# Layer 2's Strassen products: scaling, joins, key lows and half a gate tile in another order

### What is the reference?

```python
def swa_project(h, w_in):
    z = h @ w_in                         # queries, keys, values, gate
    ...
    return q, k, v, gate

def swa_sample_attention(q, k, v, buf_k, buf_v, sinks, past_len):
    kk = jnp.concatenate([buf_k, k], axis=1)     # kept keys, then the new one
    vv = jnp.concatenate([buf_v, v], axis=1)
    ...
    sc = jnp.einsum('btkgd,bskd->bkgts', q, kk).astype(jnp.float32) * SWA_SCALE
    p = sink_softmax(sc, valid, sinks).astype(v.dtype)
    o = jnp.einsum('bkgts,bskd->btkgd', p, vv)
    return o.reshape(b, t, SWA_Q), kk[:, t:], vv[:, t:]
```

### Which lines change?

The scaling of the fourth plain gate tile (`scale(3)`), and with it two weight sums of the first pair, come ahead of the low part of t3 on DVE. In the last pair the low part of the first key comes behind the last four joins and scalings instead of in the middle of them, followed by that of the second key. The first half of `job(4)` is multiplied ahead of the samples' first scores, in place of its first quarter; the later parts move up by one. The load of `kst` gets a semaphore of its own, so that its reader no longer waits for `vs`, too; the reader of `vs` counts 32 for 48. `key_low` gets a wait on its own earlier writes.

```diff
--- before.py
+++ after.py
@@ -2269,7 +2269,7 @@
     p1_kept, joined = late_sem("f_p1_kept"), late_sem("f_joined")
     q_out = [sem(f"f_q_out{u}") for u in range(2)]
     gate_out = [sem(f"f_gate_out{u}") for u in range(2)]
-    tail_out = sem("f_tail_out")
+    tail_out, kst_in = sem("f_tail_out"), sem("f_kst_in")
     first_f = 2 * N_OUT
     STD = (0, 1, 2, 3, 6, 7)
     n_tiles = first_f + len(STD) + 2
@@ -2467,7 +2467,7 @@
         load(first_f + 4)
         load(first_f + 5)
         sp.wait_ge(p_done, N_PROD * last_pair + ORDER.index("p4") + 1)
-        nc.sync.dma_start(g.kst[:], a["state_kT"]).then_inc(g.state_in, 16)
+        nc.sync.dma_start(g.kst[:], a["state_kT"]).then_inc(kst_in, 16)
         nc.sync.dma_start(g.vs[:], a["state_v"]).then_inc(g.state_in, 16)
         nc.sync.dma_start(g.sinks[:], a["sinks"]).then_inc(sinks_in, 16)
         sp.wait_ge(joined, len(JOINS) * len(PAIRS))
@@ -2681,7 +2681,7 @@
         act.wait_ge(joined, join_no(last_pair, "c22_scaled"))
         key_tail(1)
         act.wait_ge(k_kept, 4)
-        act.wait_ge(g.state_in, 32)
+        act.wait_ge(kst_in, 16)
         for j in range(2):
             nc.scalar.activation(g.kst[:, :, j, P - 1:P].rearrange("p b o -> p (b o)"), g.k_tail[:, j, P:P + DEC],
                                  ACT.Copy).then_inc(k_kept, 1)
@@ -2906,6 +2906,8 @@
                                                op1=ALU.subtract).then_inc(q_lo, 1)
 
         def key_low(j):
+            if j:
+                dve.wait_ge(k_lo, 4 * j)
             for ab in range(2):
                 r, other = slice(ab * 64, ab * 64 + 64), slice(64 - ab * 64, 128 - ab * 64)
                 dve.wait_ge(k_hi, 2 * j + ab + 1)
@@ -2970,7 +2972,8 @@
             weight_sums(p + 1, (3,))
             done("p4")
             add(c21, u2[:], "p4")
-            result_low(PAIRS[p][0])
+            if p < last_pair:
+                result_low(PAIRS[p][0])
             done("p7")
             add(c22, c22, "p7")
             made_here("c22")
@@ -2987,11 +2990,13 @@
         t_low(2)
         scale(2)
         weight_sums(0, (1, 2))
-        t_low(1), t_low(4), t_low(3)
+        t_low(1), t_low(4)
         scale(3)
         weight_sums(0, (4, 3))
+        t_low(3)
         for p in range(len(PAIRS)):
             join(p)
+        result_low(PAIRS[last_pair][0])
         result_low(PAIRS[last_pair][1])
         dve.wait_ge(sinks_in, 16)
         nc.vector.tensor_scalar(g.nsinks[:], g.sinks[:], -1.0, None, ALU.mult).then_inc(negated, 1)
@@ -3145,9 +3150,11 @@
         for q in range(n_products):
             product(q)
         queries_kept(pe)
+        job(4, range(0, 2))
         for part_no in range(4):
             own = range(2 * part_no, 2 * part_no + 2)
-            job(4, own)
+            if part_no < 3:
+                job(4, range(2 * part_no + 2, 2 * part_no + 4))
             if part_no == 0:
                 pe.wait_ge(joined, join_no(last_pair, "u3"))
                 pe.wait_ge(k_kept, 6)
@@ -3873,7 +3880,7 @@
         pe.wait_ge(p_copied, 1)
 
     def mix(pe, own):
-        pe.wait_ge(g.state_in, 48)
+        pe.wait_ge(g.state_in, 32)
         for b in own:
             for gp in range(2):
                 c = b * H + gp * 8
```

### What does the profiler show before the change?

One profiled execution on the slowest core, in us unless ns is written; L12 is line 12 of the kernel. 1 busy time (PEld: TensorE's weight loads), 2 busy tenths in 40 slices (PEclk: granted clock), 3 DMA queues, 4 the chain that ended last, 5 costly groups with the idle time before them and its releaser, 6 DMA issues.

```text
span 1559.6 us, 28930 instructions
## 1 busy us (share of the span) xinstructions
PE 1527.4 (98%) x10940; PEld 1433.9 (92%) x10940; DVE 969.9 (62%) x1804; ACT 661.4 (42%) x1410; POOL 630.5 (40%) x697
## 2 busy tenths in 40 slices
PE   8999999999999999999999999999999998999998
PEld 8999999999999999999998668999999998977897
DVE  7966456776776767675766564003587897189414
ACT  7533223444444444444444443012264343389421
POOL 2644324233433333333332533550224555089622
PEclk9999999999999999999999999999999999999999
DMA  4233312111111111111125977669822335354233
GB/s 178 96 108 105 118 57 82 45 47 50 48 42 55 45 46 57 45 48 41 48 69 181 337 278 255 210 210 326 299 106 105 139 139 199 123 147 133 84 136 123
DMA packets 107980, 193.34 MB, mean 124 GB/s; under 512 B 10450, under 2 KB 70499, under 8 KB 107555
## 3 DMA queue, kind: packets, MB, share of 16 engines
q1 hardware_dynamic: 96260, 153.98, 29.5%
q10 hardware_dynamic: 6208, 21.26, 3.6%
q0 software_dynamic: 5376, 16.26, 2.8%
HBM read 137.36 MB, written 56.18 MB: 124 GB/s over the span
## 4 chain that ended last, share of the span: by engine, by line
PE 89%; DVE 4%; ACT 1%; issue 1%; DMA 1%; POOL 1%; SPq 0%; DVEq 0%; ACTq 0%
PE ps L3011 11%; PE ps L1375 9%; PE ps L3126 7%; PE ps L1445 7%; PE ps L892 7%; PE ps L809 6%; PE ps L3275 4%; PE ps L1427 4%; PE ps L1388 3%; PE ps L1381 3%; PE ps L1410 2%; PE ps L1411 2%; PE ps L1412 2%; PE ps L1413 2%; PE ps L1414 2%; PE ps L129 2%
## 5 line engine op out<-in xcount | busy, mean ns | idle before, releaser
L1070 POOL TENSOR_SCALAR b_prob<-b_prob,b_share 128x896 f32<-128x896 f32 (+7 forms) x128 | 97.3, 763 | 299.3 <-DVE b_share L1290 298.2
L1166 ACT ACTIVATE b_pth<-ps 128x512 fp32r<-128x512 f32 (+1 forms) x160 | 86.2, 555 | 88.9 <-PE ps L1427 80.4
L1158 ACT ACTIVATE b_prob<-ps,b_least 128x896 f32<-128x896 f32 (+7 forms) x128 | 95.0, 744 | 58.1 <-DVE b_least L1282 57.8
L1282 DVE CUSTOM_DVE_ANT_0 ps<-ps,b_mask 128x896 f32<-128x896 f32 (+7 forms) x128 | 97.4, 761 | 29.4 <-PE ps L1414 27.8
L1295 DVE TENSOR_TENSOR b_ptl<-ps,b_pth 128x512 fp32r<-128x512 f32 (+1 forms) x160 | 99.1, 632 | 20.7 <-ACT b_pth L1166 19.8
L1375 PE MATMUL ps<-cqh,b_w_hi 128*128 128x344 f32 x300 | 97.2, 324 | 0.3 <-DVE b_ql L1220 0.3
L1375 PE MATMUL ps<-cql,b_w_hi 128*128 128x344 f32 x300 | 96.2, 321 | 0.0
L1375 PE MATMUL ps<-cqh,b_w_lo 128*128 128x344 f32 x300 | 95.9, 320 | 0.0
L1445 PE MATMUL ps<-b_pth,b_vh 128*128 128x256 f32 x320 | 91.4, 286 | 2.0 <-DVE b_ov L1306 1.8
L1445 PE MATMUL ps<-b_pth,b_vl 128*128 128x256 f32 x320 | 89.6, 280 | 0.0
L1445 PE MATMUL ps<-b_ptl,b_vh 128*128 128x256 f32 x320 | 89.4, 279 | 0.0
(11 more groups left out here) (465 smaller groups left out, 5044.7 us busy)
## 6 DMA issues: line engine op xcount, KB each, us to landing
w_raw_d<-in_w_tiles SPq DMA_DIRECT2D x26, 512.0 KB, 4.3
c_pages<-in_cache_pages SPq DMA_DIRECT2D x80, 160.0 KB, 3.7
gate_scratch<-a_stage ACTq DMA_DIRECT2D x16, 512.0 KB, 2.6
o_scratch<-b_ov POOLq DMA_DIRECT2D x64, 128.0 KB, 2.6
q_scratch<-f_qst ACTq DMA_DIRECT2D x16, 512.0 KB, 3.5
s_q<-q_scratch SPq DMA_DIRECT2D x32, 256.0 KB, 4.1
b_gate<-gate_scratch SPq DMA_DIRECT2D x60, 128.0 KB, 2.7
c_pages<-in_cache_pages POOLq DMA_DIRECT2D x48, 160.0 KB, 4.2
```

Source lines behind the costliest of these rows:

```text
L1070: nc.gpsimd.tensor_scalar(prob[:, n % 4, 0:keys], prob[:, n % 4, 0:keys], share[:, n % 4:n % 4 + 1], 1.0, ALU.mult, ALU.mult).then_inc(nor ...
L1282: nc.vector.tensor_tensor_reduce(scores_of(n, t), scores_of(n, t), mask_of(t), 1.0, FAR, ALU.add, ALU.min, least[:, n % 4:n % 4 + 1]).then ...
```

### How long did it take before?

| what | value |
|---|---|
| median of 3 runs | 1564.21 us (1563.59 to 1564.97) |
| profiled execution, own time | 1561.36 us |
| profiled execution, span of its trace | 1559.6 us |
| PE busy | 1527.4 us, 98% of the span |
| PE's weight loads busy | 1433.9 us, 92% |
| DVE busy | 969.9 us, 62% |
| ACT busy | 661.4 us, 42% |
| POOL busy | 630.5 us, 40% |
| chain that ended last, share of PE | 89% |
| mean granted PE clock | 0.997 |

### What did the forecast say?

PE was taken to set the time, busy nearly throughout. Gains of 1.9 + 4.9 + 3.0 = 9.8 us, of which 9.4 was kept, gave 1554.8 us, between 1552.0 and 1559.5, with a 0.92 chance of faster.

### Faster or slower?

Change in run time: -0.62%.

The changed kernel takes 1553.82 us (median of five runs, 1551.49 to 1555.24) where the kernel before takes 1564.11 us (five runs): ratio 0.9938, with a 95% interval from 0.9928 to 0.9949. That is about 9.7 us less by the ratio and 10.3 by the two medians, clear of the noise though well under one per cent.

The account below looks back on a forecast made before the run.

Parts of the forecast that it names:

- The first gap: PE's idle time ahead of product p6 in layer 2's projection; nearly all of its 1.9 us were to go.
- the delayed token low: DVE's 3.0 us token low, now behind the fourth gate's scaling; claimed not needed before p7, several products later.
- The second gap: PE's idle time ahead of the samples' first scores, waiting for kept keys; all 4.9 us were to go.
- The clock term: Behind the wait for kept keys, 7 us at a granted clock of 0.56; about 3 us to come back.
- The keys were expected near 1306: Ahead of the samples' first scores: join after p7 at about 1303, then scaling and ACT's copies, keys ready near 1306.
- The sum of 9.8 us: Total gain claimed in layer 2's projection: 1.9 + 4.9 + 3.0 us, of which 9.4 was kept.
- The credit for covering the wait: Ahead of the samples' first scores, half a gate tile gives PE about 5.7 us of work, so it does not wait.
- "DVE has room": Behind the last joins, DVE was to fit the delayed key lows while PE multiplies the rest of the gate tile; no size.
- The way to the other side: Key lows slowed beside POOL delay gate scaling and softmax; PE idles at turned probabilities, clock falls, near 1565 us; no separate chance.

### Why was the prediction right?

The main cause of the outcome is that PE no longer waits for the kept keys, and that wait came from the order on DVE at the end of the last pair. Before the change, about 6 us of key lows stood ahead of the joins that the samples' scores wait for; PE idled 4.94 us there and then worked at half its clock for about 6 us. Now the stretch from the gate tile to the first value tile takes 8.16 us less, out of 10.3 in all. With DVE's order alone changed (scaling and key lows moved, all else as before) the kernel took 1556.48 us, 7.6 less than before; 3.1 of them come with the scaling moved alone (1560.99 us), the rest with the key lows. In the changed kernel with only the first key's low part put back among the joins, the keys were again complete 8.0 us behind the start of the gate tile (2.6 with the joins first), and a wait of 2.3 us returned although half a gate tile stands ahead of it.

Point by point:

- The first gap was said to be worth nearly all of the 1.9 us that PE idled ahead of p6, because the scaling would end about 2.2 us earlier. It measured 2.15 us over the pairs, both in the changed kernel and with the scaling moved alone, and the scaling ended 3.5 us earlier, counted from p1's start (1.43 us behind it instead of 4.90). That the delayed token low would not be missed held: PE shows no wait in the pairs.
- The second gap was put at 4.9 us of idle time and about 3 us of lost clock, 7.9 in all; it measured 8.16. The clock term was worked out as the time at a low granted clock times the missing share, 7 us x 0.44. What is left of 8.16 after 4.94 of idle time is 3.2, but not all of it is clock: with only a quarter of the gate tile ahead of the scores, so that PE's work has the order of the kernel before, the stretch was 7.85 us shorter than before, which leaves 2.9 for the clock and 0.3 for the half tile.
- The keys were expected near 1306 on the trace's clock, and were complete at 1305.63.
- The sum of 9.8 us stands against about 9.7 by the ratio and 10.3 by the two traces. Keeping only 9.4 of it for caution was not needed.
- The credit for covering the wait was given to the half tile, and the semaphore had no term. The half tile was not needed: with the joins ahead and only a quarter tile the kernel took 1554.13 us against 1553.82, and no wait of PE came back. What it takes beside the order, then, is the keys' own semaphore: with a quarter tile and one semaphore for keys and values the kernel took 1556.48 us, since the second megabyte landed 2.9 us after the keys were otherwise ready. The gains of the parts overlap and can't be added. Counted by the medians from the kernel with the scaling moved alone (1560.99 us), the order alone is worth 4.5 us, the half tile without the order 5.4 (1555.63 us), the order with its own semaphore 6.9, and all together 7.2.
- "DVE has room" for the delayed key lows was right, but barely, and the forecast had not sized it. The way to the other side that was named, the key lows slowed beside POOL's splitting and the softmax late for PE, did happen up to its last step:

Timeline of the changed kernel behind the joins:

```profile
1313.17 3.26 POOL L2498 TENSOR_TENSOR f_wv_lo<-w_raw_d,f_wv_hi 128x1024 fp32r<-128x1024 f32 x1
...
1319.54 2.26 DVE L3002 TENSOR_SCALAR nsinks<-sinks 128x16 f32<-128x16 f32 x1
...
1321.71 1.22 DVE L2864 TENSOR_TENSOR f_gate<-ps,f_spread 128x1032 f32<-128x1032 f32 x1
...
1324.68 1.28 ACT L3819 ACT_TABLE_LOAD   x1
...
1327.08 0.29 DVE L3848 TENSOR_SCALAR t_sc<-t_sc,t_stat 128x128 f32<-128x128 f32 x1
...
1327.72 0.27 PE L3877 MATMUL ps<-ident,t_sc 128*128 128x128 f32 x1
```

The same two instructions, the samples' probabilities and their turning by PE, in the kernel before:

```profile
1332.45 0.29 DVE L3841 TENSOR_SCALAR t_sc<-t_sc,t_stat 128x128 f32<-128x128 f32 x1
...
1335.79 0.27 PE L3870 MATMUL ps<-ident,t_sc 128*128 128x128 f32 x1
```

The eight key lows took 13.58 us in a row, single ones up to 3.3 where 1.23 is usual. The scaling of the gate tile starts at 1321.71, though the tile was finished 4.8 us earlier. ACT's pass over that tile is late with it, and behind that pass stands ACT's table load of 1.28 us for the exponents, which now lies in the path; in the kernel before it was over 1.05 us before the exponents could start. The samples' probabilities are ready at 1327.37, and PE turns them at 1327.72: 0.35 us to spare. In the kernel before they were ready at 1332.74 and turned at 1335.79, 3.05 us to spare. So the change spent 2.7 us of slack, and by these rows a further microsecond of DVE work there would have made PE wait; no run tried it.

### What carries over to other kernels?

When an engine waits, look on the releaser's own list for work that stands ahead of the releasing instruction and that nobody needs yet, and move it behind; covering the wait with other work is another way, and where both are done their gains overlap (here 4.5 us for the order alone, 5.4 for the cover alone and 7.2 for both with a semaphore apart). Count a gap in TensorE's work at its idle time plus what the granted clock loses behind it. A semaphore shared by two loads makes the reader of the first wait for the second, which shows only once the waits in front of it are gone; and work that is moved behind has a reader too, so read how much slack is left there.

### What did the runs show of the hardware?

Waits of nearly equal length were followed by different clocks, in one profiled execution each. With the first key's low part back among the joins PE idled 2.3 us and the granted clock stayed at 1.00. With a quarter tile and one semaphore it idled 2.4 us, and the clock fell to 0.50 when the wait was already over; in both, PE then worked through the same 16 small matmuls of the scores and went on with the gate tile. In the kernel before, with 4.94 us of idle time, it fell in the last microsecond of the wait; with the scaling moved alone (5.1 us) it fell 2.3 us before the end. The low level in all of them is 0.50, which is 1.2 of 2.4 GHz. It ended 6 to 8 us after the longer waits, and over 3 us after it had begun in the shorter case. The Trainium skill, page "TensorE: Matmul & The Clock Gate", section "What's actually happening", gives these two states of the clock and says that the chip sets them by how busy the engine has lately been; these traces agree on the two levels.

DVE and POOL slowed one another. A key low of 1.23 us took up to 3.32 us while POOL split value weights, and POOL's cast of 1.04 us took 2.04 and its subtraction of 2.39 us took 3.27 beside the key lows. A 128x16 instruction of DVE took 2.26 us while POOL's subtraction ran and 0.17 us with the quarter tile and one semaphore, where POOL had finished a microsecond before. The Trainium skill, page "SBUF — State Buffer", section "SBUF: two separate sides", describes the port pair that the two engines share as a lock held for the whole instruction, where the loser waits; for DVE it names instructions with two SBUF inputs, as a key low has, or in a two-port mode. The longer key lows fit that; which mode the 128x16 instruction ran in no trace shows, and no run here took POOL's work away to show the cause by itself.
